# Half of a router product ahead of an output product, and a gather split 4 + 4 instead of 5 + 3, in a decoder trunk

## The chip, the cores and the metric

One core of a Trainium2 chip runs the whole program. The metric is device time in microseconds for one execution, the median of several. PE is TensorE (its matrix products; PEld are its weight loads), DVE is VectorE, ACT is ScalarE, POOL is GpSimd, and SP is the engine whose queue issues nearly all the DMAs. Each engine runs its own program in order; engines wait for each other by semaphores.

## What is computed

Two layers of a hybrid decoder on 256 tokens of width 1024, all in float32. Each layer adds three mixers to the running h:

```python
for l in range(DEPTH):                       # 2
    h = h + hybrid_mixer(rms_norm(h), ...)   # state space branch, top-k attention, gates, w_out
    h = h + cross_attention(rms_norm(h), rms_norm(mem), w_cq, w_ckv, w_co)
    h = h + hier_moe(rms_norm(h), w_group, w_router, w_gate_e, w_up_e, w_down_e)
return rms_norm(h, norm_final)
```

The change lies between the last two: where `w_co` closes the cross attention, and where `hier_moe` chooses experts. There each token gets 4 group logits and 32 expert logits (one product with 36 columns, the router product), the best group, two experts in it, and their weights. Each expert is silu(t W_gate) * (t W_up), then W_down, with 256 hidden columns.

## The kernel before

The 256 tokens are two tiles of 128 (t = 0, 1); the width is 8 blocks of 128 (KC = 8). `make_order` (L88) writes out by hand one list of stages, ORDER. PE, DVE and ACT each go through this one list and run their own part of each stage, so the list sets the order of work on every engine. A stage that an engine has no part in is skipped by it. SP's and POOL's programs are written separately.

Products go into 8 PSUM banks in turn, one job per bank. `filled(engine, job)` waits until PE has filled a bank, `drained(engine, job)` until DVE or ACT has emptied it; `free` on PE waits for the job 8 places earlier and for further jobs that it is given.

The stages at the end of a layer's list, with what each engine does:

- ("open", ("co", n), t) and ("part", ("co", n), t): first and second half of the output product `w_co`, half n of the columns, tile t, four blocks of k each (PE, L853). After "part", DVE adds the bank to h (L1967), sums squares (L1971), and after n = 1 gives the mean square (L1974), from which POOL makes the inverse root (L771).
- ("hX", t, n): PE transposes four blocks of h, tile t, half n (L827), once co half n of tile t is in h; ACT copies them to hT (L1355). For ("hX", 1, 1) the four are split into two banks, one copied by DVE (L1979), one by ACT.
- ("router", t): the router product of tile t, 8 blocks of hT as stationary operands (PE, L1180). For tile 1 its first 4 blocks are issued inside stage ("hX", 1, 1), behind the transposes. Then DVE's `route` (L2050): bias, group, top two; L2079 writes the flags of the chosen experts.
- ("exps", t) and ("xn2", t): ACT's exponentials (L1512, L1514) and the scaling of h into xn (L1345).
- ("rank", t): a product with a triangle (PE, L1160 to L1167) ranks the tokens of each expert; DVE (L2091) adds it to the keys. For tile 0 DVE then writes the selection matrix of the first pass (L2104).
- ("early", a, b): gather products of tile 0 for blocks a to b - 1 (PE, L1186): xn's block stationary, the selection moving, 256 columns. They need no result of tile 1.
- ("count",): tokens of each expert.

Behind the list stands `expert_pass` (PE, L1204). A pass serves one group, 32 tokens at most for each of its 8 experts, in two blocks b of four experts. The first pass of a layer (`opened`) finishes the gather with tile 1's products (`gather_rest`). Every second block that is done releases a copy: DVE copies blocks 0, 1 and 4, 5 (L2152), ACT blocks 2, 3 and 6, 7 (L1521). The gate products (L1240) of block k wait for its copy. Then come the up products, the transposes of the slot weights (L1258), the down products (L1283), and the scatter into h (L1300).

Expert weights come through SP's queue, each load waiting until its buffer is free: the first gate weights and half of the up weights early; the second half of the up weights (L690) and a down load (L666) once PE has filled the last output product, co half 1 of tile 1; the first half of the second gate weights (L703) once the first pass has used gate blocks 0 to 3 (`gate_half_used`, L1242); its other half and all later gate and up loads (L675) once PE has used the part that they overwrite.

Of the kernel before, what the change touches and what calls it, by code (L numbers as in the profile page):

```python
# [31 lines left out]
KC = D // P  # L32
# [55 lines left out]
def make_order():  # L88
    o = [("norm", 0)] + [("hT", 0, i) for i in range(4)]
    o += [("small",), ("sums", "h0"), ("kv",), ("dt",), ("qi",), ("acum",), ("kT",), ("kiT",), ("xbc", 0), ("acumT",), ("qiT", 0), ("qiT", 1), ("xbc", 1)]  # L90
    o += [("idx", 0, 0), ("topk", 0), ("xbc", 2)]
    o += [("idx", 1, i) for i in range(2)] + [("topk", 1), ("xbc", 3), ("xbc", 4), ("presum",), ("xbc", 5)]
    o += [("q", 0)] + [("xT", i) for i in range(4)] + [("bT",), ("q", 1)] + [("xT", i) for i in range(4, 8)]
    o += [("cb", 0), ("cb", 1)]
    for n, (t, g) in enumerate(SSD):
        o += [("decay", n)]
        if n:
            o += [("join", ("z", (n - 1) // 2), (n - 1) % 2), ("ssd", n - 1)]
        o += [("part", ("z", n // 2), n % 2), ("mask", n)]
        if n in (1, 3):  # L100
            o += [("qT", n - 1), ("qT", n)]
        if n == len(SSD) - 2:
            o += [("zsilu", 0), ("zsilu", 1)]
    o += [("join", ("z", 3), 1), ("ssd", len(SSD) - 1), ("zsilu", 2), ("zsilu", 3)]
    for m in range(len(PAIRS) + 2):
        if 1 <= m <= len(PAIRS):
            o += [("soft", 2 * m - 2), ("soft", 2 * m - 1)]
        if m > 2:
            o += [("join", GATES[(m - 1) // 2], (m - 1) % 2)]
        if m == 5:  # L110
            o += [("sigmoid", 1)]
        if m < len(PAIRS):
            o += [("score", m)]
        o += [("part", GATES[m // 2], m % 2)]
        if m < 4:
            o += [("ygate", 2 * m), ("ygate", 2 * m + 1)]
        if m in (2, 4):
            o += [("yvar", m // 2 - 1)]
        if m in (3, 5):
            o += [("ynorm", m // 2 - 1)]  # L120
        if 1 <= m <= len(PAIRS):
            o += [("probT", 2 * m - 2), ("probT", 2 * m - 1)]
        if m >= 2:
            o += [("pv", m - 2)]
        if m >= 6:
            o += [("yT", i) for i in range(4 * m - 24, 4 * m - 20)]
    o += [("join", GATES[3], 1), ("sigmoid", 0)]
    o += [("sums", "att"), ("atto", 0), ("sums", "y"), ("atto", 1), ("ssdo", 0), ("mem",), ("ssdo", 1), ("sums", "merged")]
    o += [("memT", i) for i in range(4)] + [("sums", "mem"), ("wo", 0), ("wo", 1)]
    o += [("norm", 1), ("ck", 0)] + [("hT", 1, i) for i in range(4)] + [("ck", 1), ("sums", "h")]  # L130
    o += [("cv", 0), ("cv", 1), ("cq", 0)]
    o += [("part", ("cq", 1), 0), ("join", ("cq", 1), 0), ("xscore", 0), ("xscore", 1)]
    o += [("part", ("cq", 1), 1), ("xsoft", 0), ("xsoft", 1), ("join", ("cq", 1), 1), ("xprobT", 0), ("xprobT", 1)]
    o += [("xscore", 2), ("xscore", 3), ("xsoft", 2), ("xpv", 0), ("xsoft", 3), ("xpv", 1), ("open", ("co", 0), 0)]
    o += [("xprobT", 2), ("xprobT", 3), ("xpv", 2), ("xpv", 3), ("rwg",)]
    o += [("part", ("co", 0), 0), ("part", ("co", 1), 0), ("open", ("co", 0), 1), ("hX", 0, 0), ("hX", 0, 1)]
    o += [("part", ("co", 0), 1), ("router", 0), ("open", ("co", 1), 1), ("exps", 0), ("xn2", 0), ("hX", 1, 0), ("rank", 0)]
    o += [("part", ("co", 1), 1), ("early", 0, 1), ("hX", 1, 1), ("router", 1), ("xn2", 1), ("early", 1, 7), ("exps", 1)]
    o += [("rank", 1), ("count",), ("early", 7, 8)]
    return o  # L140

# [134 lines left out]
def trunk(nc, x, mem, w_in, w_ssd_o, w_attn_o, w_out, w_cq, w_ckv, w_co, w_group, w_router,  # L276
          w_gate, w_up, w_down, params, consts, gain_final, out):
    with ExitStack() as ctx:
# [542 lines left out]
        def _(pe):  # L821
# [91 lines left out]
            def stage(l, st):  # L913
# [189 lines left out]
                elif kind == "xpv":  # L1103
                    n = st[1]
                    pr, t = divmod(n, 2)
                    drained(pe, l, JOB[(("xprobT", n), 0)])
                    job = JOB[(st, 0)]
                    free(l, job)
                    for j in range(4):
                        ch = (4 * pr + j) * P  # L1110
                        for s in range(2):
                            ins = nc.tensor.matmul(bank[bank_of(job)][:, j * P:(j + 1) * P], cv[:, s, ch:ch + P],  # L1112
                                                   pT[:, n % 4, (j // 2 * 2 + s) * P:(j // 2 * 2 + s + 1) * P],
                                                   start=s == 0, stop=s == 1)
                    ins.then_inc(filled_s, 1)
                elif kind == "hX":

                    _, t, n = st
                    drained(pe, l, JOB[(("co", n), t)])
                    jobs = [JOB[(st, i)] for i in range(2) if (st, i) in JOB]  # L1120
                    each = KC // 2 // len(jobs)
                    for i, job in enumerate(jobs):
                        first = KC // 2 * n + i * each
                        transposes(l, job, [h[:, t, k * P:(k + 1) * P] for k in range(first, first + each)])
                    if t == 1 and n == 1:
                        job = JOB[(("router", 1), 0)]
                        free(l, job, [JOB[(("hX", 1, 0), 0)]])
                        router(job, 1, range(KC // 2))
                elif kind == "router":
                    t = st[1]  # L1130
                    job = JOB[(st, 0)]
                    if t == 0:
                        pe.wait_ge(rwg_rdy, l + 1)
                        free(l, job, [JOB[(("hX", 0, 1), 0)]])
                        ins = router(job, t, range(KC))
                    else:
                        all_drained(pe, l, [JOB[(("hX", 1, 1), i)] for i in range(2)])
                        ins = router(job, t, range(KC // 2, KC))
                    ins.then_inc(filled_s, 1)
                elif kind == "early":  # L1140

                    _, a, b = st
                    if a == 0:
                        pe.wait_ge(sel0_rdy, l + 1)
                        pe.wait_ge(norm1_rdy, l * 3 + 2)
                        all_drained(pe, l, [JOB[(("hX", 1, 0), 0)], JOB[(("rank", 0), 0)]])
                    for c in range(a, b):
                        if c == 4:
                            all_drained(pe, l, [JOB[(("co", 1), 1)], JOB[(("hX", 1, 1), 0)]])
                        gather(FIRST_GATHER, c, 0, c % 2 == 0, False)  # L1150
                elif kind == "rank":

                    t = st[1]
                    job = JOB[(st, 0)]
                    us = cols(rt, R_US, TT, G * E)
                    b = bank[bank_of(job)][:, 0:G * E]
                    free(l, job)
                    if t == 0:
                        pe.wait_ge(oh_rdy, l * TT + 1)
                        ins = nc.tensor.matmul(b, tris, us[:, 0, :], start=True, stop=True)  # L1160
                    else:
                        nc.tensor.matmul(b, ones, us[:, 0, :], start=True, stop=False)
                        also = JOB[(("count",), 0)]
                        free(l, also)
                        nc.tensor.matmul(bank[bank_of(also)][:, 0:G * E], ones, us[:, 0, :], start=True, stop=False)
                        pe.wait_ge(oh_rdy, l * TT + 2)
                        ins = nc.tensor.matmul(b, tris, us[:, 1, :], start=False, stop=True)  # L1167
                    ins.then_inc(filled_s, 1)
                elif kind == "count":
                    us = cols(rt, R_US, TT, G * E)  # L1170
                    nc.tensor.matmul(bank[bank_of(JOB[(st, 0)])][:, 0:G * E], ones, us[:, 1, :], start=False,
                                     stop=True).then_inc(filled_s, 1)
# [31 lines left out]
            def expert_pass(u, spared, opened=False, early_rows=False):  # L1204

                x = xg_ahead if early_rows else xg
                if opened:
                    pe.wait_ge(sel_rdy, u * 2 + 1)
                    gather_rest(range(KC // 2 + 1))
                elif not early_rows:  # L1210
                    pe.wait_ge(sel_rdy, u * 2 + 1)
                    gather_both(range(KC))
# [3 lines left out]
                for b in range(NB):  # L1216
                    for i in range(PARTS):
# [7 lines left out]
                        for k in range(KC):  # L1225
                            if halved and k == KC // 2:
                                pe.wait_ge(up_part_in[i], (u * NB + (b + 1)) * 16)
                            if opened and b == 0 and i == 0:

                                if k == KC // 2:  # L1230
                                    gather_rest(range(KC // 2 + 1, KC))
                                if k % 2 == 0:
                                    pe.wait_ge((xgv_rdy, xga_rdy)[k // 2 % 2], u * 2 + (k // 4 + 1))
                            elif b == 0 and i == 0 and k % 4 == 0:
# [1058 lines left out]
```

## Time and profile before

| | |
|---|---|
| median of the timed runs | 1501.4 us |
| lowest of them | 1500.63 us |
| the profiled execution | 1500.15 us |
| its span, first to last instruction | 1498.3 us |
| mean granted clock of TensorE | 0.972 |
| PE / DVE / ACT busy | 92% / 56% / 26% of the span |
| HBM traffic | 238 GB/s over the span |

The page gives shares over the whole span. The stretches differ: the two mixers of a layer are long runs of matmuls, and the end of each layer (from about 540 to 740 us, and from about 1280 to 1480) reads expert weights at over 400 GB/s. Times below count from the start of the span. In the rows of a timeline the columns are start, duration, engine, line, operation, output <- input, tile shape, count, and in brackets the idle time of the engine before it with what ended it; neighbouring instructions of one kind are merged into one row, so a row's duration covers all its instructions.

### The profile page before, as it was taken

To read this page: it belongs to the slowest core of one execution; us is meant where nothing else is said; L and a number is where in the kernel's file an instruction comes from. 1 tells how busy PE (TensorE), PEld (TensorE's weight loads), DVE (VectorE), ACT (ScalarE), POOL (GpSimd) and SP (SyncE) were. 2 spreads that over 40 slices of the span, in tenths; PEclk is the share of its full clock that TensorE was granted. 3 is DMA by queue.
4 is the path that set the end of the run, shared out by engine and by line. 5 is a ranking of instruction groups with operands and counts; after the bars stand their busy time and mean duration, and the time that the engine had idled before them with its cause. 6 is when DMAs were issued, how large, how long until landed. Compare 5 with 4: busy or idle time off the path is not lost.

```text
span 1498.3 us, 23980 instructions
## 1 busy us (share of the span) xinstructions
PE 1383.5 (92%) x9670; PEld 1098.7 (73%) x9670; DVE 842.5 (56%) x1605; ACT 382.9 (26%) x867; POOL 71.1 (5%) x65
## 2 busy tenths in 40 slices
PE   8999999999999998867699999999999999978675
PEld 7888888899999664424288888889999996534242
DVE  5477878796875341212165878787958653312022
ACT  2222567421111111101122235576111021111001
POOL 0000420000000000000000014100000000000000
PEclk9999999999999999989999999999999999999897
DMA  9435443353662789999963455433346646999995
GB/s 312 168 115 180 169 155 113 114 197 113 225 229 85 309 347 409 419 415 417 382 237 125 157 183 178 147 114 135 120 157 214 219 160 267 388 406 416 418 418 242
DMA packets 119262, 358.56 MB, mean 239 GB/s; under 512 B 12016, under 2 KB 14448, under 8 KB 103792
## 3 DMA queue, kind: packets, MB, share of 16 engines
q1 hardware_dynamic: 118608, 354.93, 62.4%
q8 instruction: 78, 1.28, 0.4%
q0 software_dynamic: 544, 2.10, 0.4%
q14 instruction: 32, 0.26, 0.1%
HBM read 355.89 MB, written 1.11 MB: 238 GB/s over the span
## 4 chain that ended last, share of the span: by engine, by line
PE 80%; DMA 15%; DVE 3%; issue 1%; SPq 0%; ACT 0%; DVEq 0%; POOL 0%; POOLq 0%; ACTq 0%
PE bank L903 21%; PE bank L906 18%; PE bank L872 13%; DMA ga<-in_w_down_e 12%; PE bank L853 5%; PE bank L1240 5%; PE bank L1186 4%; PE bank L827 3%; DMA wring<-in_w_up_e 3%; PE bank L1300 2%; PE bank L1023 2%; PE bank L1283 1%; PE bank L1112 1%; PE bank L1099 1%; PE bank L1048 1%
## 5 line engine op out<-in xcount | busy, mean ns | idle before, releaser
L872 PE MATMUL bank<-hT,wring 128*128 128x256 f32 x896 | 196.2, 380 | 0.0
L872 PEld LDWEIGHTS bank<-hT,wring 128*128 128x128 f32 x896 | 169.3, 190 | 23.9 <-issue 0.7
L1240 PE MATMUL bank<-wring,big 128*32 128x256 f32 x1536 | 105.1, 433 | 34.6 <-DMA wring<-in_w_up_e 18.7
L1240 PEld LDWEIGHTS bank<-wring,big 128*32 128x32 f32 x1536 | 52.3, 124 | 85.2 <-issue 22.2
L2197 DVE TENSOR_TENSOR h<-bank,h 128x512 f32<-128x512 f32 x64 | 44.3, 692 | 115.2 <-PE bank L1300 115.2
L2188 DVE TENSOR_TENSOR big<-bank,big 128x256 f32<-128x256 f32 x16 | 6.8, 424 | 148.8 <-ACT big L1532 148.8
L1793 DVE SCALAR_TENSOR_TENSOR scr<-bank,prm,scr 128x255 f32<-128x255 f32 (+1 forms) x144 | 62.7, 477 | 46.8 <-ACT scr L1366 44.0
L903 PE MATMUL bank<-hT,wring 128*128 128x128 f32 x736 | 86.9, 276 | 0.8 <-DVE btok L1650 0.8
L903 PEld LDWEIGHTS bank<-hT,wring 128*128 128x128 f32 x736 | 84.2, 192 | 3.4 <-issue 2.1
L1186 PE MATMUL bank<-big,xn 128*128 128x256 f32 x256 | 73.3, 443 | 12.5 <-DVE big L2104 12.3
L1186 PEld LDWEIGHTS bank<-big,xn 128*128 128x128 f32 x256 | 66.0, 334 | 22.3 <-DVE big L2104 16.0
L1331 ACT ACTIVATE ga<-bank 128x256 f32<-128x256 f32 x48 | 18.4, 383 | 247.8 <-PE bank L903 173.1
L903 PE MATMUL bank<-big,wring 128*128 128x128 f32 x704 | 80.9, 275 | 0.0
L903 PEld LDWEIGHTS bank<-big,wring 128*128 128x128 f32 x704 | 79.9, 192 | 0.1
L906 PE MATMUL bank<-wring,hT 128*128 128x256 f32 x336 | 77.1, 379 | 0.0
L906 PE MATMUL bank<-wring,xn 128*128 128x256 f32 x320 | 72.3, 379 | 0.0
L906 PEld LDWEIGHTS bank<-wring,hT 128*128 128x128 f32 x336 | 63.5, 190 | 11.0 <-issue 2.9
L906 PEld LDWEIGHTS bank<-wring,xn 128*128 128x128 f32 x320 | 60.6, 190 | 11.6 <-issue 3.8
L1300 PE MATMUL bank<-big 128*128 128x512 f32 x128 | 62.2, 618 | 0.1
L1620 DVE TENSOR_TENSOR wring<-wring 128x1024 f32<-128x1024 f32 (+1 forms) x44 | 59.5, 1353 | 1.2
L853 PE MATMUL bank<-wring,qq 128*128 128x512 f32 x128 | 56.9, 595 | 0.0
L1532 ACT ACTIVATE big<-bank 128x256 f32<-128x256 f32 x16 | 6.1, 383 | 197.4 <-PE bank L1240 197.4
(366 smaller groups left out, 2314.7 us busy)
## 6 DMA issues: line engine op xcount, KB each, us to landing
wring<-in_w_in SPq DMA_DIRECT2D x68, 1024.0 KB, 7.2
wring<-in_w_gate_e SPq DMA_DIRECT2D x14, 4096.0 KB, 18.7
wring<-in_w_up_e SPq DMA_DIRECT2D x14, 4096.0 KB, 23.0
wring<-in_w_ssd_o SPq DMA_DIRECT2D x16, 1024.0 KB, 6.2
wring<-in_w_ckv SPq DMA_DIRECT2D x16, 1024.0 KB, 7.3
scr<-in_w_down_e SPq DMA_DIRECT2D x8, 2048.0 KB, 24.8
ga<-in_w_down_e SPq DMA_DIRECT2D x8, 2048.0 KB, 28.0
qq<-in_w_down_e SPq DMA_DIRECT2D x8, 2048.0 KB, 23.4
```

The costliest lines, as they stand in the source:

```text
L827: ins = nc.tensor.transpose(b[:, i * P:(i + 1) * P], src, ident)
L853: ins = nc.tensor.matmul(bank[bank_of(job)][:, 0:width], src[:, k, t * P:(t + 1) * P], wring[:, SLOT[c], k, 0:width], start=i == 0, stop=i ...
L872: ins = nc.tensor.matmul(bank[bank_of(job)][:, i * SEQ:(i + 1) * SEQ], wring[:, SLOT[c], k, m:m + P], src[:, k, :], start=n == 0, stop=n = ...
L903: ins = nc.tensor.matmul(b[:, i * P:(i + 1) * P], w[:, j, i * P:(i + 1) * P], x[:, j, :], start=j == 0, stop=j == k - 1)
L906: ins = nc.tensor.matmul(b[:, 0:HALF_W], x[:, j, :], w[:, j, :], start=j == 0, stop=j == k - 1)
L1023: ins = nc.tensor.matmul(bank[bank_of(job)][:, i * SP_:(i + 1) * SP_], mm_[:, (n + 1) % 2, i * P:(i + 1) * P], xdt[:, n % 2, i * SP_:(i + ...
L1186: return nc.tensor.matmul(bank[banks[c // 2]][:, (c % 2) * E * S:(c % 2 + 1) * E * S], xn_eighth[:, k, c, :], sel[:, k, :], start=start, s ...
L1240: ins = nc.tensor.matmul(bank[b][j * S:(j + 1) * S, i * F:(i + 1) * F], x[:, k, e:e + S], up_part[i][:, j, k * F:(k + 1) * F], start=k == ...
L1300: nc.tensor.matmul(bank[6 + n][:, :], selT[:, b, k * P:(k + 1) * P], yg[:, n * NCOL:(n + 1) * NCOL], start=True, stop=True).then_inc(sct_s, 1)
L1620: V.tensor_tensor(out, a, b, ALU.subtract).then_inc(wsum_rdy, 1)
L1793: ins = V.scalar_tensor_tensor(conv[:, m % 2, i, k:SEQ], b[:, i * SEQ:(i + 1) * SEQ - k], prm[:, w:w + 1], conv[:, m % 2, i, k:SEQ], ALU.m ...
L2197: V.tensor_tensor(hh, bank[6 + n][:, :], hh, ALU.add).then_inc(add_s, 1)
```

## The change

Three edits. A new stage ("halfrouter", 1) holds the first half of tile 1's router product. It stands behind ("rank", 0) and ahead of ("part", ("co", 1), 1); before, these four blocks were issued at the end of ("hX", 1, 1). Its wait for the copy of ("hX", 1, 0) moves with it. Second, one early gather, block 1, moves from behind ("router", 1) to ahead of it. Third, `expert_pass` issues four products of tile 1's gather ahead of the first gate products and four between blocks 3 and 4, where it was five and three. Only PE has a part in the new stage; jobs, banks and the programs of the other engines stay as they are.

```diff
@@ make_order
-    o += [..., ("exps", 0), ("xn2", 0), ("hX", 1, 0), ("rank", 0)]
-    o += [("part", ("co", 1), 1), ("early", 0, 1), ("hX", 1, 1), ("router", 1), ("xn2", 1), ("early", 1, 7), ("exps", 1)]
+    o += [..., ("exps", 0), ("xn2", 0), ("hX", 1, 0), ("rank", 0), ("halfrouter", 1)]
+    o += [("part", ("co", 1), 1), ("early", 0, 1), ("hX", 1, 1), ("early", 1, 2), ("router", 1), ("xn2", 1), ("early", 2, 7), ("exps", 1)]
     o += [("rank", 1), ("count",), ("early", 7, 8)]
@@ PE, stage
                         transposes(l, job, [h[:, t, k * P:(k + 1) * P] for k in range(first, first + each)])
-                    if t == 1 and n == 1:
-                        job = JOB[(("router", 1), 0)]
-                        free(l, job, [JOB[(("hX", 1, 0), 0)]])
-                        router(job, 1, range(KC // 2))
+                elif kind == "halfrouter":
+                    job = JOB[(("router", 1), 0)]
+                    free(l, job, [JOB[(("hX", 1, 0), 0)]])
+                    router(job, 1, range(KC // 2))
@@ PE, expert_pass
-                    gather_rest(range(KC // 2 + 1))
+                    gather_rest(range(KC // 2))
@@ PE, expert_pass, in front of gate block k == KC // 2
-                                    gather_rest(range(KC // 2 + 1, KC))
+                                    gather_rest(range(KC // 2, KC))
```

## Rows read from the trace of the kernel before

**Rows 1.** The page's first line.

```profile
span 1498.3 us, 23980 instructions
```

**Rows 2.** Windows, layer 0: stretch, us, busy time of engines, granted clock, DMA share, GB/s.

```profile
521.00:526.00 5.00, 5.00 (x17) 2.64 (x16) 1.93 (x12) 1.94 (x5) 0.00 (x0) 1.00 0.58 244
538.00:539.00 1.00, 1.00 (x17) 0.50 (x7) 0.00 (x0) 0.00 (x0) 0.00 (x0) 1.00 0.19 74
540.00:541.00 1.00, 0.91 (x13) 0.44 (x16) 1.00 (x5) 0.53 (x2) 0.00 (x0) 1.00 0.60 102
545.00:585.00 40.00, 36.85 (x344) 19.69 (x336) 10.50 (x21) 5.49 (x12) 0.00 (x0) 1.00 1.02 419
585.00:588.00 3.00, 0.00 (x0) 0.00 (x0) 0.00 (x1) 0.00 (x0) 0.00 (x0) 1.00 0.94 355
595.00:600.00 5.00, 4.53 (x35) 1.37 (x35) 0.00 (x0) 1.58 (x3) 0.00 (x0) 1.00 0.99 370
600.00:735.00 135.00, 99.99 (x867) 50.64 (x870) 23.96 (x46) 11.20 (x24) 0.00 (x0) 0.88 1.02 417
```

**Rows 3.** SP's DMA queue in order of time, layer 0.

```profile
526.77 0.42 SPq L666 DMA_DIRECT2D qq<-in_w_down_e  x1
538.81 4.13 SPq L703 DMA_DIRECT2D wring<-in_w_gate_e  x2
...
583.80 0.37 SPq L675 DMA_DIRECT2D wring<-in_w_gate_e  x1
593.75 0.37 SPq L675 DMA_DIRECT2D wring<-in_w_up_e  x1
```

**Rows 4.** Timeline of layer 0, around the last output product.

```profile
521.94 1.13 ACT L1345 ACTIVATE xn<-h,sums 128x1024 f32<-128x1024 f32 x1
...
522.55 3.68 PE L853 MATMUL bank<-wring,qq 128*128 128x512 f32 x8
...
522.98 0.57 ACT L1355 ACTIVATE hT<-bank 128x512 f32<-128x512 f32 x1
...
527.09 0.42 PEld L827 LDWEIGHTS bank<-cst,h 128*128 128x128 f32 x4 [0.70 <-DVE h L1967]
...
527.58 1.87 PE L1180 MATMUL bank<-btok,hT 128*128 128x36 f32 x16
...
527.88 0.42 DVE L1979 COPY hT<-bank 128x256 f32<-128x256 f32 x1
```

**Rows 5.** Timeline of layer 0, early gathers, tile 1's flags and rank product.

```profile
529.29 3.22 PE L1186 MATMUL bank<-big,xn 128*128 128x256 f32 x12
...
532.00 0.18 DVE L2079 TENSOR_SCALAR rt<-rt 128x32 f32<-128x32 f32 x1
...
532.68 0.30 PEld L1167 LDWEIGHTS bank<-rt,cst 128*128 128x128 f32 x2
```

**Rows 6.** Timeline of layer 0, gather copies and the first gate products.

```profile
535.45 0.88 DVE L2152 TENSOR_SCALAR big<-bank,prm_ffn 128x256 f32<-128x256 f32 x2 [1.48 <-PE bank L1186]
...
536.77 1.93 PE L1240 MATMUL bank<-wring,big 128*32 128x256 f32 x32
...
539.59 0.88 DVE L2152 TENSOR_SCALAR big<-bank,prm_ffn 128x256 f32<-128x256 f32 x2 [2.14 <-PE bank L1186]
...
540.52 0.59 PEld L1240 LDWEIGHTS bank<-wring,big 128*32 128x32 f32 x16 [0.39 <-DVE big L2152]
```

**Rows 7.** Timeline of layer 1, the copy of ("hX", 1, 0) and the load L703.

```profile
1263.43 0.57 ACT L1355 ACTIVATE hT<-bank 128x512 f32<-128x512 f32 x1
...
1279.22 4.11 SPq L703 DMA_DIRECT2D wring<-in_w_gate_e  x2
```

**Rows 8.** Timeline of layer 0, the up product ahead of the load at 593.75.

```profile
588.28 5.35 PE L1240 MATMUL bank<-wring,hT 128*32 128x256 f32 x64 [4.01 <-DMA wring<-in_w_up_e]
```

**Rows 9.** Windows of layer 0: an idle time of PE, and the start of the product of rows 8.

```profile
571.65:572.63 0.98, 0.00 (x0) 0.00 (x1) 0.00 (x0) 0.93 (x3) 0.00 (x0) 1.00 1.06 443
589.50:592.00 2.50, 2.50 (x28) 1.31 (x24) 0.00 (x0) 0.00 (x0) 0.00 (x0) 0.50 1.01 426
```

More of the change, by code:

```diff
@@ L136, in make_order @@
     o += [("part", ("co", 0), 0), ("part", ("co", 1), 0), ("open", ("co", 0), 1), ("hX", 0, 0), ("hX", 0, 1)]
-    o += [("part", ("co", 0), 1), ("router", 0), ("open", ("co", 1), 1), ("exps", 0), ("xn2", 0), ("hX", 1, 0), ("rank", 0)]
-    o += [("part", ("co", 1), 1), ("early", 0, 1), ("hX", 1, 1), ("router", 1), ("xn2", 1), ("early", 1, 7), ("exps", 1)]
+    o += [("part", ("co", 0), 1), ("router", 0), ("open", ("co", 1), 1), ("exps", 0), ("xn2", 0), ("hX", 1, 0), ("rank", 0), ("halfrouter", 1)]
+    o += [("part", ("co", 1), 1), ("early", 0, 1), ("hX", 1, 1), ("early", 1, 2), ("router", 1), ("xn2", 1), ("early", 2, 7), ("exps", 1)]
     o += [("rank", 1), ("count",), ("early", 7, 8)]
```

## The prediction

> **What bounds the kernel now.** Durations come from the profiled execution, 1500.15 us around a span of 1498.3 [rows 1]; two timed ones read 1500.63 and 1501.4, which is the median. I read three views in this order. First the windows of the first layer's end, for the transfers: once the experts run, the weight stream holds 417 to 419 GB/s, from 545 to 735, with two shallow dips (355 and 370 GB/s); just before, from 538 to 541, it is nearly empty, 74 GB/s in the first microsecond and 102 in the last [rows 2]. A stream at its ceiling ends when its start and its dips let it, so what counts is when the load after the empty stretch is issued. Second, the DMA queue of SP in order of time: that load is the first half of the second gate weights, L703, at 538.81 [rows 3]; the code issues it when the gate products of blocks 0 to 3 are done. Third, the timeline back from there: PE is busy without a gap from 521 to 526 [rows 2], and from 522.55 every step hangs on the last output product, co half 1 of tile 1 (L853): its sum into h on DVE, tile 1's transposes (527.09), its router product (527.58) [rows 4], its routing on DVE, the rank product, the selection [rows 5], the gathers, the first gate products [rows 6]. Anything put ahead of 522.55 moves all of this; anything taken out behind it moves the rest back. Layer 1 runs the same steps about 740.4 us later [rows 7].
>
> **The half router product moved ahead.** It takes 8 of the 16 instructions that run in 1.87 us, so 0.94 us of PE [rows 4]. It issues no DMA. It used to stand behind hX(1,1), while DVE and ACT copied those transposes out; in its new place nothing covers it, because PE had no gap there [rows 2].
>
> It also brings its wait along: hX(1,0) must have been copied to hT by ACT. In the old place that copy was long done. In the new one it is not, since ACT's stages stand in order and the scaling of xn's tile 0 (L1345) runs first, 521.94 to 523.07; the copy (L1355) ends at 522.98 + 0.57 = 523.55 [rows 4]. A wait released by DVE's copy shows 0.05 us from the copy's end (539.59 + 0.88 = 540.47) to the next weight load (540.52) [rows 6]. So the half product starts at 523.60 and ends at 524.54, where the output product began at 522.55: **+2.0 us**, about 1.05 of it the wait. Queued behind this wait on PE are the output product, the first gather and hX(1,1); DVE waits for the output product, and so do SP's second half of the up weights and the down load at 526.77 [rows 3], which move with it. Bounds: 0.94 if the copy were in time; 2.2 if the first product also pays for its own weight load.
>
> Does PE really stand? At 527.09 it starts tile 1's transposes after an idle time ended by DVE's sum into h [rows 4], although the half router product behind them had had its data since 523.55: a wait at the head of PE's program holds the ready matmuls behind it.
>
> **What hX(1,1)'s shadow holds now.** Behind the transposes PE had the half router product, 527.58 to 528.52; now it has one gather. Twelve gather instructions ran in 3.22 us [rows 5], so a gather, which is two, takes 0.54. The second router half needs the copies: 527.88 + 0.42 + 0.05 = 528.35 [rows 4]. The gather is through at 528.12, so the half starts at 528.35 instead of 528.52, at most 0.17 earlier. I take 0.1 (bounds 0 and 0.17).
>
> **One gather fewer ahead of tile 1's rank product.** Before, six gathers from 529.29 kept PE past the routing flags: they are written by 532.00 + 0.18 = 532.18, yet the rank product's weight load is at 532.68 [rows 5]. With five it would be at 532.14, so DVE's 532.23 (with the 0.05) becomes the limit: 0.45 earlier, and with the 0.1 above 0.55. I take **-0.5** for both steps together (bounds 0.45 and 0.6). The selection and gathers then stand at 2.0 - 0.5 = +1.5.
>
> The Trainium skill, "TensorE: Matmul & The Clock Gate", section "Back-to-back issue gap", gives warm matmuls N/2.4 + 2.5 ns, 109 ns at 256 columns. The twelve instructions show 268 ns each, so the measurement decides [rows 5]. By that rule, an estimate, a gather would be 0.22 us, and this step and the next would give back 0.22 each: a layer would come to 2.0 - 0.1 - 0.22 - 0.22 = 1.46, on the same side.
>
> **Four gathers, not five, ahead of the gate.** Five end where the gate starts, 536.77. Four would end at 536.23; DVE's first copy is done at 535.45 + 0.88 = 536.33, 536.38 with the release [rows 6]. So the gate starts 0.39 sooner, and DVE becomes its wait. The load L703 comes at 2.0 - 0.5 - 0.39 = **+1.1 us** (0.9 to 1.4 from the bounds above, the wait taken as real). The fifth gather is not gone: it now stands between blocks 3 and 4, ahead of the gathers whose copy block 4 already waits for (the weight load at 540.52, released by DVE [rows 6]). That wait grows: 0.54 - 0.39 = 0.15 later than before. The end of the first gate part, and all of PE behind it, stands at 1.5 + 0.15 = +1.65.
>
> **From PE to the stream.** At 418 GB/s the 74 of the first microsecond are 0.2 us of flow, the 102 of the last 0.25: the loads issued up to 526.77 are through at 538.2, and L703's bytes flow from 540.75, 1.9 us after its issue. Moved, the first is 540.2, and the second 539.9 + 1.9 = 541.8 [rows 2, 3]. The stretch shrinks but stays, and the stream behind it starts 1.1 later. One later load can slip further: that of 583.80 follows PE, at +1.65, and the stream is just running dry there (355 GB/s over 3 us, 0.45 us lost against 418). So up to 0.55 more may be lost; but the next dip (370 GB/s over 5 us, 0.57 lost) is that of a load (593.75) which follows an up product that itself waited 4.01 us for a landing, at 588.28: it moves with the stream, and a first dip that grew is filled again here [rows 2, 3, 8]. I take 1.1 + 0.1 = **+1.2 us for the layer**; the upper bound is PE's 1.65. From 600 to 735 nothing else dips [rows 2], so the delay is carried to the layer's end, and by the h it hands on to the PE-bound start of layer 1.
>
> Layer 1: ACT's copy ends at 1263.43 + 0.57 = 1264.00, and L703 is issued at 1279.22 [rows 7], the same distance as 523.55 to 538.81 within 0.05. Again +1.2.
>
> **The sum.** 2 x 1.2 = +2.4 us on the profiled 1500.15 is 1502.5. The three readings have the mean 1500.7, and the median shown is 1.25 above the profiled one; on the mean I get **1503.1 us**, slower by 0.16%.
>
> **Rivals.**
> - *The wait is free.* If ACT copied hX(1,0) before it scaled xn, only the 0.94 would stay, and 0.94 - 0.5 - 0.39 = +0.05 a layer, up to 0.6 at PE: 1500.8 to 1501.9. For it: nothing but the order of two ACT stages makes the copy late. Against it: ACT's program and the two rows in that order [rows 4]. Chance 0.08.
> - *Not slower: the dips take it up.* Place: the two dips of layer 0 and their like in layer 1. Price: 0.45 + 0.57 = 1.02 of the 1.1 is gone if both close, which leaves about +0.2 in all, 1500.9. It decides once the loads behind the dips move a microsecond less than the stream does. Against it: the first is tied to PE, which moves more than the stream [rows 3, 6]. Chance 0.06.
> - *PE's chain sets the end.* If the dip at 585 grows and is not filled again, each layer pays 1.65: 1500.7 + 3.3 = 1504.0. It belongs to the forecast's case and sets its upper side.
> - *The clock falls.* After the long wait near 588, PE ran at a granted clock of 0.50, the 1.2 GHz level; after an idle 0.98 us at 571.65 it stayed at 1.00, 2.4 GHz [rows 9]. The new wait is 1.05 us beside busy stretches, so I expect no fall. With one, the output product's 3.68 us [rows 4] would double: +3.7 a layer on top, 1510.5. Chance 0.03. The Trainium skill, "TensorE: Matmul & The Clock Gate", section "Why this matters for your kernels", warns of idle gaps between matmul bursts; by it the new wait is a step in the wrong direction, and the row after 571.65 shows none.
>
> **Chances and range.** The forecast, slower by 2 to 4 us, gets 0.78; the free wait 0.08, the dips 0.06, the clock 0.03, 0.05 for what I don't see. From the lower bound (0.9 a layer on the lowest reading, 1500.15) to the upper (1.65 a layer on the highest, 1501.4) it is 1501.9 to 1504.7; the free wait's upper part and a little run-to-run spread widen that to 1501.2 to 1505.5. Two per cent, about what a measurement of this kernel can tell from no change, is 30 us. No case reaches it: faster 0.01, same 0.98, slower 0.01.
>
> **What would show it.** A PE wait of about 1 us ended by ACT's hT copy (L1355 before), ahead of the half router product; the output product about 2.0 later against the rank product of tile 0 than now; tile 1's rank product released by DVE's flags instead of by PE; a gate start released by DVE's copy; a longer wait at gate block 4; L703 later by about 1.1 against tile 0's rank product, and the landing of the last down rows later by about 1.2 in each layer. I am wrong if ACT's copy comes before the scaling of xn, if L703 does not move, or if the stream's dips after it change by more than half a microsecond.

## The result

| | before | changed |
|---|---|---|
| median, runs of one series | 1500.77 us | 1504.3 us |
| span of the profiled execution | 1498.3 us | 1501.2 us |
| ratio, 95% interval | | 1.0028, 1.002 to 1.0035 |

The changed kernel is slower by about 3.5 us by the medians and 4.2 us by the ratio (3.0 to 5.3 by its interval), far inside the 2% that count as no change, and inside the predicted range. The forecast was +2.4. One run of the kernel before that read 4983.28 us is left out of the ratio.

The profile after, its timeline of layer 0 around the last output product (columns as in [rows 4]):

```profile
521.95 0.31 PE L1160 MATMUL bank<-rt,cst 128*128 128x32 f32 x2
...
522.52 0.57 ACT L1355 ACTIVATE hT<-bank 128x512 f32<-128x512 f32 x1
...
523.14 1.08 PE L1180 MATMUL bank<-btok,hT 128*128 128x36 f32 x8 [0.89 <-ACT hT L1355]
...
524.06 3.68 PE L853 MATMUL bank<-wring,qq 128*128 128x512 f32 x8
...
533.48 0.18 DVE L2079 TENSOR_SCALAR rt<-rt 128x32 f32<-128x32 f32 x1
...
533.72 0.30 PEld L1167 LDWEIGHTS bank<-rt,cst 128*128 128x128 f32 x2
...
536.48 0.88 DVE L2152 TENSOR_SCALAR big<-bank,prm_ffn 128x256 f32<-128x256 f32 x2 [1.49 <-PE bank L1186]
...
537.51 1.94 PE L1240 MATMUL bank<-wring,big 128*32 128x256 f32 x32
...
540.81 0.88 DVE L2152 TENSOR_SCALAR big<-bank,prm_ffn 128x256 f32<-128x256 f32 x2 [2.33 <-PE bank L1186]
```

The new wait is there: PE stands 0.89 us in front of the half router product, released by ACT's copy. The executions differ in how late they reach this place (ACT's copy starts at 522.98 before and at 522.52 here), so all comparisons below are distances from the start of tile 0's rank product (L1160), which stands 0.57 us ahead of that copy in both kernels. By it the output product is 1.97 us later than before, and tile 1's rank product 1.47; that one now starts right behind DVE's flags, 533.48 + 0.18 = 533.66 against 533.72, where six gathers held it before [rows 5]. The flags hold it only just: its weight load comes 0.26 us behind that of the product before it, which was 0.22 in the kernel before. The gate start follows DVE's copy in the same way, 536.48 + 0.88 = 537.36 against 537.51; the profile names no releaser there, so this is read from the times.

SP's queue, answering [rows 3], and below it the same load in layer 1 [rows 7]:

```profile
539.54 4.62 SPq L703 DMA_DIRECT2D wring<-in_w_gate_e  x2
...
585.02 0.37 SPq L675 DMA_DIRECT2D wring<-in_w_gate_e  x1
595.76 0.37 SPq L675 DMA_DIRECT2D wring<-in_w_up_e  x1
...
1281.92 4.60 SPq L703 DMA_DIRECT2D wring<-in_w_gate_e  x2
```

L703 is 1.19 and 1.16 us later, and its two halves now lie 4.62 - 0.37 = 4.25 us apart instead of 4.13 - 0.37 = 3.76. The gate load is 1.68 later, the up load behind it 2.47.

Windows, answering [rows 2] (stretch, us, busy time and count of PE, PEld, DVE, ACT, POOL, granted clock, DMA share, GB/s). The first three begin 4, 42 and 52 us behind L703 of layer 0; the fourth is the first of them in layer 1:

```profile
543.54:553.54 10.00, 8.56 (x107) 3.77 (x104) 2.17 (x11) 1.76 (x5) 0.00 (x0) 1.00 1.00 397
581.54:591.54 10.00, 6.19 (x92) 3.28 (x88) 1.96 (x4) 0.00 (x0) 0.00 (x0) 0.82 1.01 416
591.54:603.54 12.00, 10.55 (x88) 3.82 (x80) 1.55 (x3) 1.96 (x4) 0.00 (x0) 0.87 0.98 381
...
1285.92:1295.92 10.00, 8.48 (x107) 3.76 (x104) 2.13 (x10) 1.71 (x5) 0.00 (x0) 1.00 1.00 390
```

The first three in the kernel before, at the same distances behind its L703:

```profile
542.81:552.81 10.00, 8.56 (x103) 3.41 (x100) 1.75 (x8) 1.96 (x4) 0.00 (x0) 1.00 1.03 418
580.81:590.81 10.00, 5.99 (x92) 3.27 (x87) 1.47 (x4) 0.00 (x0) 0.00 (x0) 0.92 0.98 400
590.81:602.81 12.00, 10.56 (x78) 3.67 (x70) 2.47 (x4) 1.96 (x4) 0.00 (x0) 0.93 1.00 403
```

Here the time leaves the forecast. A stream at 418 GB/s lost 10 x (1 - 397/418) = 0.50 us between the two gate halves, where there was no dip before: the same ten microseconds held 418. The dip at the next gate load is nearly gone (0.05; before 400 GB/s, 0.43). The third, behind the second pass's up product, has grown to 12 x (1 - 381/418) = 1.06 (before 403 GB/s, 0.43).

And the end of the layer's stream, PE's last down product of layer 0 and of layer 1, after and then before:

```profile
742.24 1.92 PE L1283 MATMUL bank<-ga,big 128*32 128x512 f32 x16 [1.46 <-DMA ga<-in_w_down_e]
...
1484.93 1.92 PE L1283 MATMUL bank<-ga,big 128*32 128x512 f32 x16 [0.99 <-DMA ga<-in_w_down_e]
```

```profile
740.70 1.92 PE L1283 MATMUL bank<-ga,big 128*32 128x512 f32 x16
...
1482.12 1.92 PE L1283 MATMUL bank<-ga,big 128*32 128x512 f32 x16 [0.40 <-DMA ga<-in_w_down_e]
```

In the changed kernel it waits for the landing of the last down rows. It stands 2.00 us later than before in layer 0 and 1.27 in layer 1. Between the two layers nothing changes in these two profiles: from layer 0's last down product to layer 1's rank product it is 522.16 us in both kernels.

### The profile page after: what moved, and what is told of

It is laid out like the page before. It is cut to its first block, busy times and chain, and to the rows that moved or that the text cites. A ratio compares the mean times of both kernels' runs of the same rounds, so it can differ in the third digit from the quotient of the medians.

```text
span 1501.2 us, 23980 instructions
## 1 busy us (share of the span) xinstructions
PE 1380.8 (92%) x9670; PEld 1097.1 (73%) x9670; DVE 842.6 (56%) x1605; ACT 382.7 (25%) x867; POOL 70.1 (5%) x65
## 4 chain that ended last, share of the span: by engine, by line
PE 80%; DMA 15%; DVE 3%; issue 1%; ACT 1%; SPq 0%; DVEq 0%; POOL 0%; POOLq 0%; ACTq 0%
PE bank L903 21%; PE bank L906 18%; PE bank L872 13%; DMA ga<-in_w_down_e 10%; PE bank L1240 5%; PE bank L853 5%; DMA wring<-in_w_up_e 4%; PE bank L1186 4%; PE bank L827 3%; PE bank L1300 2%; PE bank L1023 2%; PE bank L1283 1%; PE bank L1112 1%; PE bank L1099 1%; PE bank L1048 1%
## 5 line engine op out<-in xcount | busy, mean ns | idle before, releaser
L1240 PE MATMUL bank<-wring,big 128*32 128x256 f32 x1536 | 101.7, 423 | 33.2 <-DMA wring<-in_w_up_e 19.2
```

The source lines that it names most:

```text
L1240: ins = nc.tensor.matmul(bank[b][j * S:(j + 1) * S, i * F:(i + 1) * F], x[:, k, e:e + S], up_part[i][:, j, k * F:(k + 1) * F], start=k == ...
```

## The experiments

My theory: the wait for ACT's copy and the half product put all of PE behind them late, one to one; the fewer gathers give a part back; the stream carries the rest to the end. Rivals: it is the 4 + 4 split that costs; the moved work is absorbed by waits; the clock falls under the output product. The second edit, the moved early gather, was not run by itself; what it gives back is read from the trace alone. Times in the table are the kernel's and that of the kernel before measured with it. Every kernel does the whole computation; some do more than is needed, as said there.

| kernel | us | before, us | ratio, 95% interval |
|---|---|---|---|
| split_alone | 1500.59 | 1500.01 | 1.0004 (0.9995 to 1.0013) |
| five_three | 1503.59 | 1500.01 | 1.0023 (1.0014 to 1.0032) |
| copy_first | 1503.27 | 1500.01 | 1.0023 (1.0014 to 1.0032) |
| behind_output | 1499.38 | 1500.01 | 0.9993 (0.9984 to 1.0002) |
| behind_again | 1500.19 | 1500.31 | 0.9999 (0.9990 to 1.0008) |
| wide_ahead | 1510.64 | 1500.31 | 1.0072 (1.0056 to 1.0087) |
| five_times | 1514.58 | 1500.46 | 1.0092 (1.0076 to 1.0107) |
| after_again | 1503.88 | 1500.46 | 1.0023 (1.0013 to 1.0033) |
| after_keep | 1504.27 | 1500.46 | 1.0025 (1.0015 to 1.0034) |
| behind_keep | 1499.16 | 1500.46 | 0.9991 (0.9982 to 1.0000) |
| after_up | 1502.8 | 1499.53 | 1.0022 (1.0013 to 1.0031) |
| before_up | 1500.63 | 1499.53 | 1.0005 (0.9996 to 1.0014) |

Their profiles, as shifts against the kernel before in us (layer 0 / layer 1), and the stream lost in the three dips of layer 0, worked out from windows as above. The reference is one profile of the kernel before; in before_up, which differs from it only at the start of layer 1, the last down products stand at 0.00 and +0.36, so differences of that size are not told from noise:

| kernel | output product | L703 | end of first gate part | last down product | dips, layer 0 |
|---|---|---|---|---|---|
| before | 0 | 0 | 0 | 0 | 0.00, 0.43, 0.43 |
| changed | +1.97 / +1.97 | +1.19 / +1.16 | +1.68 / +1.65 | +2.00 / +1.27 | 0.50, 0.05, 1.06 |
| after_again | +1.97 / +1.97 | +1.19 / +1.17 | +1.68 / +1.66 | +1.05 / +1.45 | 0.69, 0.05, 0.00 |
| after_up | +1.97 / +1.97 | +1.19 / +1.17 | +1.68 / +1.66 | +2.42 / +1.22 | 0.53, 0.02, 1.41 |
| five_three | +1.97 / +1.98 | +1.49 / +1.48 | +1.49 / +1.48 | +1.39 / +1.76 | 0.00, 0.69, 0.63 |
| split_alone | 0.00 / 0.00 | -0.32 / -0.33 | +0.17 / +0.17 | -0.49 / +0.32 | 0.57, 0.00, 0.29 |
| copy_first | +1.62 / +1.62 | +0.84 / +0.82 | +1.33 / +1.32 | +0.74 / +1.21 | 0.67, 0.00, 0.55 |
| behind_output | 0.00 / +0.01 | -0.79 / -0.74 | -0.30 / -0.25 | -0.73 / -0.09 | 0.69, 0.00, 0.03 |
| wide_ahead | +5.41 / +5.40 | +4.61 / +4.60 | +5.11 / +5.10 | +4.95 / +4.56 | 0.81, 0.00, 0.40 |

**The split alone.** The kernel before with the third edit only:

```diff
-                    gather_rest(range(KC // 2 + 1))
+                    gather_rest(range(KC // 2))
-                                    gather_rest(range(KC // 2 + 1, KC))
+                                    gather_rest(range(KC // 2, KC))
```

> The kernel before with only the gather split 4 + 4; the half router product stays behind hX(1,1). Distances are counted from the start of ACT's scaling of xn's tile 0 (L1345); before it is 16.87 us to the load L703 and 218.8 to the last down landing of layer 0. Theory (the weight stream sets the end, the split trades an earlier L703 against a later end of the first gate part): L703 at 16.5 (0.39 earlier), the first gate part 0.15 later, and between the two halves of the second gate weights a dip of about 0.6 us as in the changed kernel (324 to 401 GB/s at 546 to 550), so a layer changes by -0.4 + 0.6 = +0.2 and the time by 0 to +0.5 us. Rival, the split is what costs the changed kernel its time: +3 us or more. Rival, only L703 counts: -0.8 us.

No change in time is shown. The trace shows what the split does: L703 comes 0.32 earlier, the end of the first gate part 0.17 later, and between the gate halves a dip opens that the kernel before does not have. Its windows, between the halves and at the next gate load:

```profile
545.00:549.50 4.50, 3.06 (x42) 1.27 (x38) 0.42 (x1) 0.77 (x2) 0.00 (x0) 1.00 0.98 352
...
585.00:588.00 3.00, 0.09 (x4) 0.09 (x8) 0.00 (x0) 0.00 (x0) 0.00 (x0) 1.00 1.03 418
```

What the earlier issue of the first half wins, the later issue of the second loses. The dip at the next gate load, 355 GB/s before [rows 2], is closed here.

**The changed kernel with five and three.** The reverse of that edit.

> The changed kernel with the old split 5 + 3, so only the half router product and the one early gather are moved. Theory: the output product 2.0 later than before, the rank product of tile 1 1.5 later, L703 at 16.87 + 1.5 = 18.4, no dip between the gate halves, the dip near 587 closed by about 0.35; a layer costs +1.1 to +1.5, the time is +2.2 to +3.0 us against before. Rival, the dip behind the split is no effect of the split: it is there in this run too and the time is that of the changed kernel with 0.4 a layer on top, about +4.5. Rival, the split causes most of the loss: under +1 us.

Slower than before by about as much as the changed kernel, so the loss does not come from the split. L703 and the end of the gate part are both at +1.49, the halves 4.12 - 0.37 = 3.75 apart as before, and the first dip is away while the second is back:

```profile
545.00:550.00 5.00, 3.56 (x54) 1.60 (x50) 0.42 (x1) 0.77 (x2) 0.00 (x0) 1.00 1.02 414
...
585.00:588.00 3.00, 0.00 (x0) 0.00 (x0) 0.62 (x1) 0.00 (x0) 0.00 (x0) 0.85 0.95 355
```

So the first dip belongs to the 4 + 4 split, in all kernels and both layers: 0.48 to 0.86 with it, none without it. The second dip goes mostly the other way: 0.4 to 0.7 in every layer end with 5 + 3, under 0.25 in 19 of the 22 with 4 + 4 (0.4 to 0.5 in the other three).

**ACT copies before it scales.** The changed kernel with two ACT stages exchanged:

```diff
-    ("exps", 0), ("xn2", 0), ("hX", 1, 0), ("rank", 0), ("halfrouter", 1)
+    ("exps", 0), ("hX", 1, 0), ("xn2", 0), ("rank", 0), ("halfrouter", 1)
```

> The changed kernel with ACT copying hX(1,0) before it scales xn's tile 0, so that PE's wait ahead of the half router product is shorter. Theory: the copy starts when the transposes end and is done about 0.4 us sooner, the wait falls from 0.89 to 0.45 us, the output product stands 1.55 later than before instead of 1.97, and L703 follows by the same 0.4: +0.75 to +0.8 a layer. Time 0.8 us below the changed kernel, about +3 against before. Rival, the wait is covered and the 8 instructions alone cost: no change against the changed kernel.

The wait shrinks, but not to nothing, because now the copy itself waits for PE's transposes:

```profile
521.93 0.60 ACT L1355 ACTIVATE hT<-bank 128x512 f32<-128x512 f32 x1 [0.57 <-PE bank L827]
...
522.42 1.14 ACT L1345 ACTIVATE xn<-h,sums 128x1024 f32<-128x1024 f32 x1
...
522.58 1.08 PE L1180 MATMUL bank<-btok,hT 128*128 128x36 f32 x8 [0.54 <-ACT hT L1355]
```

0.54 instead of 0.89, and everything behind is 0.35 earlier than in the changed kernel: output product, rank product, L703 and gate end. In time that would be some 0.7 us over two layers; its ratio of 1.0023 against the changed kernel's 1.0028 and 1.0023 (after_again) does not resolve it.

**The half product behind the output product.** The same 16 instructions and the 4 + 4 split, but the half router product issued where PE otherwise waits for DVE's sum into h:

```diff
-    ("part", ("co", 1), 1), ("early", 0, 1), ("hX", 1, 1), ("router", 1), ("xn2", 1), ("early", 1, 7), ("exps", 1)
-    ("rank", 1), ("count",), ("early", 7, 8)
+    ("part", ("co", 1), 1), ("halfrouter", 1), ("hX", 1, 1), ("early", 0, 1), ("router", 1), ("xn2", 1), ("early", 1, 6), ("exps", 1)
+    ("rank", 1), ("count",), ("early", 6, 8)
```

> The half router product behind the last output product instead of ahead of it, where PE had one gather (0.61 us) and 0.41 us idle until DVE had added to h; that gather goes behind hX(1,1), one gather more goes behind the count product, and the split is 4 + 4. Theory: the output product where it was before, PE's idle time ahead of hX(1,1) gone, the second router half 0.1 to 0.17 earlier, the rank product of tile 1 0.5 earlier, L703 0.9 earlier than before (16.0), the end of the first gate part 0.35 earlier; with a dip of 0.6 between the gate halves a layer gains about 0.3, without it 0.9. Time 0.5 to 1.8 us below before. Rival, only moving work within PE's program changes nothing as the stream sets the end: same as before within 0.3 us.

> The half router product behind the output product, split 4 + 4, once more, to narrow its interval against before. Theory: L703 0.75 earlier in both layers, the end of a layer 0.1 to 0.7 earlier, time 0.5 to 1.3 us below before. Rival: no difference from before once there are twice the runs.

```profile
522.61 3.68 PE L853 MATMUL bank<-wring,qq 128*128 128x512 f32 x8
...
526.13 0.98 PE L1180 MATMUL bank<-btok,hT 128*128 128x36 f32 x8
...
527.14 0.42 PEld L827 LDWEIGHTS bank<-cst,h 128*128 128x128 f32 x4 [0.15 <-DVE h L1967]
```

The timeline shows no wait ahead of the half product: the copy has long been done, and PE's wait for DVE's sum shrinks from 0.70 [rows 4] to 0.15. The output product stands where it did and L703 is 0.75 earlier than before. By the ratios that is 3.5 to 5 us better than the changed kernel, and it says which part of the change costs: the place ahead of the output product. (Two gathers move as well here, but they stand behind the output product in both.) Against the kernel before the gain is not shown: both intervals hold 1, and the repeat, 0.12 us below before by the medians, misses its forecast of 0.5 to 1.3.

**More of the same, in two shapes.** The half router product issued five times over in its new place, the first four overwritten; and, for the same purpose with wide columns, four 512-column products with the identity ahead of it, whose result nobody reads:

```diff
+                    for i in range(4 * (KC // 2)):                                  # five_times
+                        k = i % (KC // 2)
+                        nc.tensor.matmul(bank[bank_of(job)][:, 0:G + G * E], hT[:, k, P:2 * P], rw[:, k, :], start=k == 0, stop=k == KC // 2 - 1)
+                    for _ in range(4):                                              # wide_ahead
+                        nc.tensor.matmul(bank[bank_of(job)][:, :], ident, cst[:, 0:NCOL], start=True, stop=True)
                     router(job, 1, range(KC // 2))
```

> The changed kernel with the half router product of tile 1 issued five times in its new place (four of them are overwritten by the next), which adds 32 instructions on PE ahead of the last output product. Theory (everything behind the output product hangs on it, and the weight stream starts as much later): 32 x 0.12 = 3.8 us more at the output product, the routing of tile 1, L703 and every load behind it; 3.8 a layer, 7.7 us above the changed kernel, about +11 against before. Rival, the stream or a covered stretch takes PE time up: less than half of it, under +8 against before.

> The changed kernel with four idle products of 512 columns (8 instructions of 0.43 us) on PE between the wait and the half router product; they are overwritten. This separates PE time ahead of the output product from the fallen clock that came with the narrow products of the run with five half router products. Theory (the time ahead of the output product is paid one to one, at L703 and at the end of the layer): output product +1.97 + 3.5 = +5.5, L703 +4.7, last down landing +4.7 to +5.5, granted clock 1.00 throughout, time +9 to +11 against before. Rival, the wait and not the narrow products made the clock fall there: the granted clock is 0.50 under the output product here too, and L703 is over +7.

wide_ahead is the clean dose. Its four products add 5.41 - 1.97 = 3.44 us ahead of the output product; L703 moves by 4.61 - 1.19 = 3.42 more, the last down product to +4.95 and +4.56, and the time to +10.3 us. That is 6.8 us above the changed kernel's 3.5, twice 3.4: nothing on the way absorbs it.

five_times was meant as the same dose and became something else. Its timeline and PE's windows (busy time of PE, granted clock), then those of wide_ahead:

```profile
523.50 3.76 PE L1130 MATMUL bank<-btok,hT 128*128 128x36 f32 x32 [0.89 <-ACT hT L1359]
...
528.73 6.30 PE L853 MATMUL bank<-wring,qq 128*128 128x512 f32 x8
...
523.50:526.00 2.50, 2.50 (x23) 1.00 0.09 33
526.50:528.50 2.00, 2.00 (x14) 0.67 0.00 0
529.00:534.00 5.00, 5.00 (x7) 0.50 0.00 0
```

```profile
527.50 3.68 PE L853 MATMUL bank<-wring,qq 128*128 128x512 f32 x8
...
523.50:526.50 3.00, 3.00 (x8) 1.00 0.02 5
527.60:531.00 3.40, 3.40 (x9) 1.00 0.00 0
```

In five_times the granted clock falls from 1.00 to 0.50 and the output product takes 6.30 us instead of 3.68; L703 is 8.11 later in layer 0 and 9.72 in layer 1. This profile is of the slowest of the four executions, 1519.34 us; the others read 1513.03 to 1514.86, so the fall costs less there than these shifts say. This is the rival "the clock falls", here under five times the product. In the changed kernel the output product takes its 3.68, so there the rival is dead.

**The same kernel again, and without the third dip.** The changed kernel once more; and it, and the kernel with the half product behind, with 26 idle transposes ahead of the second pass's up product, so that PE does not stand for long before it:

```diff
+                        if early_rows and b == 0 and i == 1:
+                            for _ in range(26):
+                                nc.tensor.transpose(bank[3][:, 0:P], cst[:, 0:P], ident)
```

> The changed kernel once more, for its distances in a second profile. Theory: output product +1.97, rank product +1.47, L703 +1.19, end of the first gate part +1.65 in both layers again, 0.5 to 0.7 us lost between the gate halves, nothing near the next gate load; what varies is the dip behind the up product of the second pass (1.06 and 0.26 us in the first profile), by how long PE ran at the lower granted clock. Time +3.3 to +4.2 against before.

> The changed kernel with 26 idle transposes on PE ahead of the up product of the second pass, in the wait for its weights (3.8 us idle). Theory (the granted clock of that product decides when the next up load is issued, and so the dip behind it): the product takes 3.7 us at the 2.4 GHz level instead of 5.35 to 6.33, its load is issued 1.6 to 2.6 us sooner, the dip of 0.3 to 1.1 us is gone, and the time is 0.5 to 1.3 us below the changed kernel. Rival, the dip is not set by that product: the clock stays up but the time is that of the changed kernel.

> The half router product behind the output product, the split 4 + 4, and the 26 idle transposes ahead of the up product of the second pass. Theory: the 0.75 at L703 and the dip of 0.4 to 0.8 behind the up product add up; a layer gains about 0.8 to 1.0 against before, the time is 1.5 to 2 us below before. Rival, the stream gives neither back: same as before within 0.5 us.

The second pass's up product in the changed kernel, in after_again and in after_keep (timelines; before it took 5.35 [rows 8]), for the first of them also PE's window with the granted clock in the third place:

```profile
589.30 6.33 PE L1240 MATMUL bank<-wring,hT 128*32 128x256 f32 x64 [3.81 <-DMA wring<-in_w_up_e]
...
588.00:594.00 6.00, 4.70 (x45) 0.50 1.00 421
```

```profile
589.83 5.00 PE L1240 MATMUL bank<-wring,hT 128*32 128x256 f32 x64 [3.75 <-DMA wring<-in_w_up_e]
```

```profile
589.90 3.66 PE L1243 MATMUL bank<-wring,hT 128*32 128x256 f32 x64 [0.78 <-DMA wring<-in_w_up_e]
```

The same 64 products of the same code take 6.33 or 5.00, by how much of them falls to a granted clock of 0.50 after the long wait. The load at 595.76 waits for their end, and the third dip of layer 0 is 1.06 in one execution of the changed kernel and 0.00 in another, and the last down product is at +2.00 or +1.05. With the idle transposes the product takes 3.66, the up load of layer 0 is 0.41 earlier than in the kernel before, and the third dip is away in both layers; the last down product is at +0.94 and +1.32. Yet the time is that of the changed kernel, the rival of the expectation. So the third dip goes with part of the spread of single profiles, and removing it does not show in the medians. The clock is not all that sets it: in layer 1 of five_three the product takes 5.35, as in the kernel before, and the dip is 0.98. Behind_keep is 1.3 us below before by the medians, short of the forecast 1.5 to 2, and its interval reaches 1.

**The start of layer 1.** In four of the fourteen profiles the stretch between the layers is 1.2 to 1.5 us longer: after the wait ahead of layer 1's first transposes the clock falls to 0.50, and they take 2.60 to 3.58 us instead of 1.94. After_again, the timeline and PE's windows:

```profile
752.36 3.03 PE L827 MATMUL bank<-cst,xn 128*128 128x128 f32 x16 [2.48 <-ACT xn L1341]
...
752.00:754.00 2.00, 1.64 (x11) 0.76 1.06 390
754.00:756.00 2.00, 2.00 (x12) 0.50 1.05 385
```

The first profile of the changed kernel has the same wait of 2.48 there and keeps its 1.94.

The last two kernels fill that wait with more of the idle transposes that the code already issues there:

```diff
-KEEP_UP = (10, 20)
+KEEP_UP = (10, 39)
```

> The changed kernel with 39 instead of 20 idle transposes on PE at the start of layer 1, which fill the 2.48 us that PE waits there for the normalised h. In three of the six profiles of kernels with the half router product ahead, PE ran part of the following transposes and first products at a granted clock of 0.50 and lost 1.2 to 2.2 us there; in the other profiles it did not. Theory (this fall is part of what the timed runs show beyond the 1.3 to 2.0 us of each layer's end): the clock is 1.00 from 750 to 758, the distance from layer 0's last down product to layer 1's rank product is 522.2, the time is 2.6 to 3.3 us above before, some 0.5 below the changed kernel. Rival, the fall takes no part in the median: +3.4 to +3.9 as the changed kernel.

> The kernel before with the same 39 idle transposes at the start of layer 1. Theory: its clock stays up there already, so nothing changes, within 0.5 us of before. Rival, the fall comes in some of its timed executions too: up to 1 us below before.

The expectation counts three of six profiles and up to 2.2 us. By the distances used here it is four of fourteen and 1.2 to 1.5, and one of the four, behind_keep, has no half product ahead; after_keep is another, so there the fall may hide what the closed dip gave, and no run fills both waits at once. In after_up the wait shrinks to 0.41 us and the transposes take 1.94:

```profile
752.97 1.94 PE L827 MATMUL bank<-cst,xn 128*128 128x128 f32 x16 [0.41 <-ACT xn L1341]
```

The ratio is 1.0022 where it was 1.0023 to 1.0028: if this fall is a part of the loss, it is a part too small to be told here. Before_up reads 1.1 us above before by the medians, with an interval that holds 1; the gain that the rival expected does not show.

## Why the prediction was right or wrong

- **The half product ahead**: forecast +2.0, 1.05 of it the wait and 0.94 the work; measured +1.97. The output product used to begin 0.14 after the start of the rank product, 522.55 against 522.98 - 0.57 = 522.41 [rows 4]; the half product now begins 523.14 - 521.95 = 1.19 after it, and the output product 0.92 later. That is a wait of 1.05 and a work of 0.92. The row's 0.89 is shorter because PE's idle time is counted from the modelled end of the rank product.
- **One gather fewer**: forecast -0.5, measured 1.97 - 1.47 = 0.50, with DVE's flags as the new release.
- **Four and four**: forecast a gate start 0.39 sooner, L703 at +1.1, the end of the gate part 0.15 later at +1.65; measured 1.47 - 1.20 = 0.27 sooner, L703 at +1.19 and +1.16, and the gate end at +1.68 and +1.65. Most of the missing 0.12 lies between DVE's copy and the gate products, 0.15 instead of the 0.05 that was taken.
- **From PE to the stream**: this step failed in its terms. Forecast were an unchanged stream up to the load of 583.80, a dip there that might grow by up to 0.55, and a next dip that fills it again: 1.2 a layer. The dip came earlier, between the two halves of L703, because 4 + 4 moves the second half's issue back: the load follows the end of the gate part, and I had followed that delay only to the load of 583.80. split_alone and five_three show that the dip comes with the split; that the later second half is what opens it is read from the issue times. The prediction had named a change of more than half a microsecond in the dips as a sign of being wrong, and it came: 0.50 and 0.67 in the first dip of the two layers, and 1.06 against 0.43 in the third of layer 0. The dip at 583.80 closed instead (0.02 to 0.19 in five of the six layer ends of the changed kernel, after_again and after_up, 0.48 in the sixth), and the third was 0.00 to 1.41, in part by the clock of the up product. The mean shift over these six layer ends is (2.00 + 1.27 + 1.05 + 1.45 + 2.42 + 1.22)/6 = 1.57, near PE's own 1.65, which the prediction had as the upper bound.
- **The sum**: 2 x 1.57 = 3.1, where the series measured 3.5, 3.4 and 3.3. The step above is where the mis-sized 0.4 a layer lies. The rest, 0.2 to 0.4 us by the medians, is within what these runs leave uncertain: the reference profile alone moves by 0.36 in a layer.
- **The rivals**: the free wait fell with the 0.89; copy_first shows that even the other order of ACT's stages leaves 0.54 of it. "The dips take it up" fell: one dip closed, another opened. "PE's chain sets the end" comes nearest in size, but its way, a grown dip at 583.80, was not seen in the changed kernel. The clock did not fall under the output product.

Open stay two things. The stream reached the load of 583.80 about 1.19 + 0.50 = 1.69 late and the load itself was 1.68 late, so the dip of 0.43 should have stayed; the runs tie its closing to the split, but how the split closes it no run shows. And the medians hide how the third dip is shared out over the executions: taking it away left the time as it was, which the profiles alone do not explain.

## What to carry to other kernels

Work that is moved takes its wait along: before moving it past a critical product, look at what the engine that it waits for does at that moment, and look for a wait further on that the work would fill, as behind_output did. When a step releases two loads, follow both: here a gain on the first came with a loss on the second, and a dip opened between them. In this stream, which ran at its ceiling, the delay of the first load was still there at the end, and single profiles differ by a microsecond in the dips behind it, so take several before pricing one.

## What was not expected of the hardware

The fall of the clock in five_times. PE was busy 2.50 of 2.50 and 2.00 of 2.00 us with 36-column products, and the granted clock still went from 1.00 (2.4 GHz) to 0.67 and to 0.50 (1.2 GHz), which the wide products behind then paid, 6.30 us instead of 3.68, and 6.31 in layer 1. In wide_ahead, with PE as busy but on 512-column products, it stayed at 1.00. The Trainium skill, "TensorE: Matmul & The Clock Gate", section "Why this matters for your kernels", ties the full rate to keeping TensorE busy and its loss to idle gaps. By the busy time of the profile the trace of five_times does not agree: it shows no idle time ahead of the fall but the 0.89 us wait, which costs no clock in the changed kernel. The ends of matmuls in a profile are modelled, so whether TensorE was idle between the narrow products no run here shows.
